# Order of the query blocks in two attention stages of a two-layer hybrid trunk on one Trainium2 core: 0, 1, 2, 3 becomes 0, 2, 1, 3 in the first layer

## The chip, the cores and the metric

The kernel runs on one core of one Trainium2 chip. The metric is the device time of one execution in microseconds (us); lower is better. A core has TensorE (PE, matrix products), VectorE (DVE), ScalarE (ACT) and GpSimd (POOL), each with its own in-order instruction stream, and DMA queues that are issued here by SyncE (SP) and POOL. The engines wait for each other only at semaphores.

## The reference, cut to what matters

Two layers work on 256 latent tokens and 256 context tokens of width 1024. In each layer three attentions stand side by side: differential attention (called a here), windowed grouped attention with a sink (b), and latent attention (c). The latent queries see latent and context keys, the context queries see context keys alone. Context queries exist only in the first layer, since the last layer's context output is not needed.

```python
def diff_attend(q, k, v, lam):
    s = jnp.einsum('bqhnd,bkhnd->bhnqk', q, k, preferred_element_type=jnp.float32) / math.sqrt(DIFF_D)
    p = jax.nn.softmax(s, axis=-1)
    a = p[:, :, 0] - lam * p[:, :, 1]
    return jnp.einsum('bhqk,bkhe->bqhe', a.astype(v.dtype), v)
...
        ya, yb, yc = mix_latent(q_x, kv_x, kv_c, lam, win_sink[l], band_mask, key_valid)
...
        if not last:
            q_c = mixer_q(pc, mla_q_norm_g[l], mla_w_uq[l], None)
            ca, cb, cc = mix_context(q_c, kv_c, lam, win_sink[l])
```

## The kernel before, in words

All 512 tokens stand as columns: blocks 0 and 1 of 128 are latent, blocks 2 and 3 are context. `keys` gives the first key block that a query block sees: blocks 0 and 1 take all 512 keys, blocks 2 and 3 only the last 256. A unit of attention is one pair of heads (in mode a the two halves of a differential head) with one block of 128 queries. `ph.units` lists the units; in the first layer modes a and b have eight head pairs with four blocks each, 32 units. Below, a "long" unit has 512 keys and a "short" one has 256, and a "head" is a run of four units. In the last layer these modes have two blocks each, both long, and mode c has its own list.

Each engine runs a generator over steps s, and each step has two halves, A and B. What a step does:

- PE: in A `turn(s, 0)` transposes the probabilities of unit s into the one PSUM bank TURN (L936); in B come `scores(s + 3)` (L919; in mode b with two mask products at L923 for long units), in mode b `turn(s, 1)`, in mode a `turn_output` (L967, once a head, at the first unit two heads later), and `weighted(s - 1)`, the product with the values (L957).
- ACT: in A `output(b)` (L744, once a head) and `turned_copy(s, 0)` (L732), which empties the TURN bank; in B, in mode b, `turned_copy(s, 1)`, then in mode a `inverse` and `back` (L769, once a head), and last `exp(s + 3)` (L723, two exponentials with their row sums).
- DVE: in A `normalize(s + 1)` (L825 to L828 in mode a, L831 to L834 in mode b) and in mode a once a head `squares` (L841 to L845) and `factor` (L851 to L857); in B `biases(s + 3)`, whose row maximum is L807.
- POOL: in mode a once a head the scaling at L1001.

`turn` needs the TURN bank emptied by the copy before it, and the probabilities normalized; `turn_output` needs the copy of its own step; `scores(u)` needs the score banks freed by `exp(u - 2)`, since there are two pairs of banks, used in turns (u % 2).

Between the halves PE also works on large products with weights that stream in (the gates, the latent projections, the merge of branch a). Each group of weights has two parts: a first one of 16 products (L2187, L2188; called a large tick below) and a second one of 8 (L2195; a small tick). ACT splits off the high part of the weights (L1234), DVE the low part (L1614), and one of them takes the finished tile out of PSUM. In both stages there are 28 such ticks, dealt out evenly over the halves by count, with no regard to the size of a unit:

```python
    parts = [3] + [1] * (2 * ph.steps)
    whole, so_far, out = sum(parts), 0, []
    for part in parts:
        so_far += part
        out.append(so_far * ticks // whole)
```

Mode a has 38 steps (79 parts) and mode b has 34 (71 parts).

Of the kernel before, what the change touches and what calls it, by code (L numbers as in the profile page):

```python
# [157 lines left out]
def make_plan():  # L158
# [139 lines left out]
    for ph in plan:  # L298
        ph.g, ph.n, ph.half, ph.at, ph.heads = g, n, pairs, dict(at), heads
        if ph.kind == "v":  # L300
            ph.banks = TOKEN_BANKS[(ph.src, ph.first)]
            ph.bank_used = []
            for tile, b in enumerate(ph.banks):
                ph.bank_used.append(token_tiles.get(b, 0))
                token_tiles[b] = at.get("vk", 0) + tile + 1
        pairs += ph.groups * ph.iters if ph.tiles == 2 * ph.groups else 0
        g += ph.groups * ph.iters
        if ph.head:
            assert n % BANKS == 0
            n += BANKS if ph.kind == "ffn_in" else 0  # L310
            heads += ph.kind == "ffn_in"
        else:
            n += ph.tiles * ph.iters
        if ph.kind == "attn":
            rows = ph.nq // P
            ph.units = [(b, t) for b in range(4 if ph.mode == "c" else 8) for t in range(rows)]
            ph.per_block = 2 if ph.mode == "c" else rows
            ph.outputs = len(ph.units) // ph.per_block
            u, turns = len(ph.units), 1 if ph.mode == "a" else 2
            ph.adds = {"score": u, "bias": u, "exp": u, "prob": u, "turned": u * turns, "pt": u * turns, "pv": u,  # L320
                       "yraw": ph.outputs}
            if ph.mode == "a":
                ph.adds.update(ysq=8, yln=8, yinv=8, yfactor=8, yscaled=8, yturned=8, yback=8)
            if ph.mode != "b":
                ph.adds.update(yhi=ph.outputs, ylo=ph.outputs)
            ph.steps = u + {"a": 6, "b": 2, "c": 3}[ph.mode]
        for k, v in ph.adds.items():
            at[k] = at.get(k, 0) + v
# [12 lines left out]

def build(nc, io, silu_rows, gate_rows, x_kept, out):
    plan, all_groups = make_plan()
    lambda_init = [0.8 - 0.6 * float(np.exp(-0.3 * l)) for l in range(LAYERS)]

# [2149 lines left out]
```

## Time and profile before

| | |
|---|---|
| median of 3 runs | 2784.97 us (2782.69 to 2791.33) |
| the profiled execution, its own time | 2787.24 us |
| its span, first to last instruction | 2785.6 us |
| PE busy | 2698.2 us, 97% of the span |
| DVE, ACT, POOL busy | 63%, 45%, 8% |
| mean granted clock of TensorE | 0.991 |
| chain that ended last | PE 85%, DVE 9%, ACT 3% |

The span is shorter than the execution's own time by 1.6 us, which lies around it. Busy shares are means over stages. The two stages of the change lie at about 612 to 771 us (first layer, mode a) and 771 to 950 us (first layer, mode b).

### The profile page before, as it was taken

To read this page: it belongs to the slowest core of one execution; us is meant where nothing else is said; L and a number is where in the kernel's file an instruction comes from. 1 tells how busy PE (TensorE), PEld (TensorE's weight loads), DVE (VectorE), ACT (ScalarE), POOL (GpSimd) and SP (SyncE) were. 2 spreads that over 40 slices of the span, in tenths; PEclk is the share of its full clock that TensorE was granted. 3 is DMA by queue.
4 is the path that set the end of the run, shared out by engine and by line. 5 is a ranking of instruction groups with operands and counts; after the bars stand their busy time and mean duration, and the time that the engine had idled before them with its cause. 6 is when DMAs were issued, how large, how long until landed. Compare 5 with 4: busy or idle time off the path is not lost.

```text
span 2785.6 us, 42026 instructions
## 1 busy us (share of the span) xinstructions
PE 2698.2 (97%) x15406; PEld 2259.9 (81%) x15406; DVE 1743.5 (63%) x2891; ACT 1244.0 (45%) x2212; POOL 218.9 (8%) x302
## 2 busy tenths in 40 slices
PE   8999999999999999999999999999999989998998
PEld 6888898876666776788888898888988777868996
DVE  7777376666755443358676385773677886645764
ACT  3222355236555434445222353222553576555543
POOL 0000010110100000011010000010102110000000
PEclk9999999999999999999999999999999999999999
DMA  7555356421111221145455455553555322425654
GB/s 282 180 198 184 99 175 224 145 86 39 46 46 39 69 84 49 53 152 182 165 191 167 118 173 177 193 191 109 158 186 176 118 76 69 125 76 159 226 181 152
DMA packets 105634, 384.42 MB, mean 138 GB/s; under 512 B 12049, under 2 KB 12321, under 8 KB 103569
## 3 DMA queue, kind: packets, MB, share of 16 engines
q1 hardware_dynamic: 85250, 303.34, 33.8%
q0 software_dynamic: 20240, 79.14, 8.7%
q8 instruction: 92, 1.51, 0.2%
q14 instruction: 52, 0.43, 0.1%
HBM read 379.27 MB, written 3.16 MB: 137 GB/s over the span
## 4 chain that ended last, share of the span: by engine, by line
PE 85%; DVE 9%; ACT 3%; DMA 1%; issue 1%; POOL 0%; SPq 0%; DVEq 0%; ACTq 0%; POOLq 0%
PE ps L2187 22%; PE ps L2195 22%; PE ps L2188 22%; PE ps L957 3%; PE ps L936 3%; DVE wlo L1614 2%; PE ps L919 2%; PE ps L2251 1%; PE ps L2253 1%; PE ps L2248 1%; PE ps L909 1%; DVE mx L807 1%; ACT prob L723 1%; PE ps L2127 1%; PE ps L2278 1%
## 5 line engine op out<-in xcount | busy, mean ns | idle before, releaser
L1614 DVE TENSOR_TENSOR wlo<-raw,whi 128x1024 fp32r<-128x1024 f32 x570 | 696.1, 1229 | 425.4 <-ACT whi L1234 424.5
L2187 PE MATMUL ps<-xhi,whi 128*128 128x512 f32 (+1 forms) x2432 | 820.8, 352 | 6.1 <-DVE xlo L1805 5.3
L1234 ACT ACTIVATE whi<-raw 128x1024 fp32r<-128x1024 f32 x570 | 602.8, 1058 | 501.4 <-PE ps L2195 411.5
L2188 PE MATMUL ps<-xlo,whi 128*128 128x512 f32 (+1 forms) x2432 | 813.5, 349 | 0.0
L2187 PEld LDWEIGHTS ps<-xhi,whi 128*128 128x128 f32 x2432 | 462.5, 190 | 70.6 <-DVE xlo L1805 6.5
L2188 PEld LDWEIGHTS ps<-xlo,whi 128*128 128x128 f32 x2432 | 462.6, 190 | 57.4
L2195 PE MATMUL ps<-xhi,wlo 128*128 128x512 f32 (+1 forms) x2432 | 505.4, 350 | 2.5 <-DVE wlo L1614 2.5
L2195 PEld LDWEIGHTS ps<-xhi,wlo 128*128 128x128 f32 x2432 | 399.4, 190 | 60.5 <-DVE wlo L1614 3.1
L1944 DVE SCALAR_TENSOR_TENSOR work<-ada,work 128x1024 f32<-128x1024 f32 x256 | 299.4, 1220 | 5.9 <-DMA ada<-in_ada_rows 5.9
L807 DVE TENSOR_REDUCE mx<-ps 128x2 f32<-128x1024 f32 (+1 forms) x120 | 125.2, 1045 | 196.1 <-PE ps L915 81.9
L2187 PE MATMUL ps<-ghi,whi 128*128 128x256 f32 (+1 forms) x792 | 233.5, 320 | 0.1
L2188 PE MATMUL ps<-glo,whi 128*128 128x256 f32 (+1 forms) x792 | 232.4, 318 | 0.0
L1524 ACT ACTIVATE ghi<-tmp 128x512 f32 (+2 forms) x88 | 51.0, 579 | 344.2 <-DVE tmp L2026 344.2
L2026 DVE TENSOR_TENSOR tmp<-tmp,ps 128x512 f32<-128x512 f32 (+1 forms) x88 | 54.7, 622 | 181.8 <-PE ps L2195 181.8
L2187 PEld LDWEIGHTS ps<-ghi,whi 128*128 128x128 f32 x792 | 150.8, 190 | 11.5 <-issue 0.8
L2188 PEld LDWEIGHTS ps<-glo,whi 128*128 128x128 f32 x792 | 150.8, 190 | 10.4
L2195 PE MATMUL ps<-ghi,wlo 128*128 128x256 f32 (+1 forms) x792 | 141.7, 319 | 3.5 <-DVE wlo L1614 3.5
L2195 PEld LDWEIGHTS ps<-ghi,wlo 128*128 128x128 f32 x792 | 118.1, 190 | 14.5 <-DVE wlo L1614 4.1
L936 PE MATMUL ps<-ident,prob 128*128 128x128 f32 x640 | 106.9, 282 | 22.2 <-ACT turned_b L732 8.6
L936 PEld LDWEIGHTS ps<-ident,prob 128*128 128x128 f32 x640 | 72.6, 142 | 54.1 <-issue 28.1
L1107 POOL DMA_DIRECT2D ada<-in_ada_rows x128 | 68.7, 537 | 607.8 <-DVE work L1944 604.9
L723 ACT ACTIVATE prob<-ps,mx 128x512 f32<-128x512 f32 (+1 forms) x144 | 87.4, 613 | 58.3 <-DVE mx L807 53.0
(253 smaller groups left out, 3394.5 us busy)
## 6 DMA issues: line engine op xcount, KB each, us to landing
raw<-in_ffn_in SPq DMA_DIRECT2D x192, 512.0 KB, 4.7
ada<-in_ada_rows POOLq DMA_DIRECT2D x128, 512.0 KB, 4.0
raw<-in_merge SPq DMA_DIRECT2D x96, 512.0 KB, 3.4
raw<-in_ffn_out SPq DMA_DIRECT2D x72, 512.0 KB, 3.5
raw<-in_v_a SPq DMA_DIRECT2D x32, 512.0 KB, 4.2
raw<-in_qk_a SPq DMA_DIRECT2D x32, 512.0 KB, 3.5
raw<-in_ffn_out SPq DMA_DIRECT2D x36, 384.0 KB, 3.1
raw<-in_out_rows SPq DMA_DIRECT2D x22, 512.0 KB, 4.4
```

The costliest lines, as they stand in the source:

```text
L723: last = act.activation(prob(u)[:, n, 0:nk], ps[:, SCORE + 2 * e + n, 0:nk], ACT.Exp, bias=shift[:, e, n:n + 1], accum_out=sm[:, r, n:n + 1])
L807: largest = dve.tensor_reduce(mx[:, e, :], ps[:, SCORE + 2 * e:SCORE + 2 * e + 2, 0:nk], AX_X, ALU.max, negate=True)
L919: last = pe.matmul(o, q[half, b, cols], k[half, kb, ks], start=True, stop=not masked)
L936: last = pe.transpose(ps[:, TURN, cs], prob(u)[:, n, cs], ident[:, :])
L957: last = pe.matmul(ps[rows, OUT, to:to + P], a, w, start=kc == kc0, stop=kc == T // P - 1)
L1107: pool.dma_start(ada[:, slot, :], src).then_inc(ada_loaded[slot], 16)
L1234: act.activation(whi[:, g.ring(SPLIT), :], raw[:, g.ring(RAW), :], ACT.Copy).then_inc(hi_ready, 1)
L1614: dve.tensor_tensor(wlo[:, g.ring(SPLIT), :], raw[:, g.ring(RAW), :], whi[:, g.ring(SPLIT), :].bitcast(F32), ALU.subtract).then_inc(lo_rea ...
L1944: dve.scalar_tensor_tensor(products[:, s, :], ada[:, slot, :], 1.0, c_all[:, s * D:(s + 1) * D], ALU.mult, ALU.mult, accum_out=to).then_in ...
L2187: pe.matmul(o, w, hi[:, first + c, ph.span], start=start, stop=False)
L2188: pe.matmul(o, w, lo[:, first + c, ph.span], start=False, stop=False)
L2195: last = pe.matmul(ps[:, n.ring(BANKS), ph.span], wlo[:, s, col:col + P], hi[:, first + c, ph.span], start=False, stop=stop)
```

## The change

In the first layer's modes a and b the list of units takes a head's blocks in the order 0, 2, 1, 3. Long and short units then take turns, where before two long ones were followed by two short ones. Every engine follows the same list; no operation is added or removed, and the dealing of the ticks stays.

```diff
         if ph.kind == "attn":
             rows = ph.nq // P
-            ph.units = [(b, t) for b in range(4 if ph.mode == "c" else 8) for t in range(rows)]
+            order = (0, 2, 1, 3) if rows == 4 and ph.mode != "c" else range(rows)
+            ph.units = [(b, t) for b in range(4 if ph.mode == "c" else 8) for t in order]
```

## Rows read from the trace of the kernel before

**Rows 1.** Busy us by stretch: PE, PEld, DVE, ACT, POOL, clock, DMA share, GB/s

```profile
612.00:771.00 159.00, 148.30 (x776) 106.22 (x775) 112.57 (x286) 96.97 (x244) 20.88 (x18) 0.99 0.14 44
771.00:950.00 179.00, 169.41 (x1074) 117.44 (x1073) 93.36 (x246) 96.96 (x261) 0.00 (x0) 0.98 0.14 42
```

**Rows 2.** Timeline of PE in mode a: start, duration, instruction, idle before

```profile
627.10 1.13 PE L919 MATMUL ps<-qk_a 64*128 64x512 f32 x4
628.16 1.16 PE L957 MATMUL ps<-v_a,turned_a 128*128 128x128 f32 x8
629.16 0.38 PE L936 MATMUL ps<-ident,prob 128*128 128x128 f32 x2
...
669.92 0.70 PE L919 MATMUL ps<-qk_a 64*128 64x256 f32 x4
670.56 0.71 PE L957 MATMUL ps<-v_a,turned_a 128*128 128x128 f32 x4
671.11 0.60 PE L936 MATMUL ps<-ident,prob 128*128 128x128 f32 x4
671.63 0.70 PE L919 MATMUL ps<-qk_a 64*128 64x256 f32 x4
673.01 0.63 PE L967 MATMUL ps<-ident,tmp 128*128 128x128 f32 x4 [0.67 <-issue]
```

**Rows 3.** Timeline of DVE in the same place: a long and a short maximum

```profile
666.21 1.22 DVE L807 TENSOR_REDUCE mx<-ps 128x2 f32<-128x1024 f32 x1
...
670.67 0.69 DVE L807 TENSOR_REDUCE mx<-ps 128x2 f32<-128x512 f32 x1 [1.27 <-PE ps L919]
```

**Rows 4.** Timeline of ACT in the same place: exponentials and the copies behind them

```profile
667.46 0.69 ACT L723 ACTIVATE prob<-ps,mx 128x512 f32<-128x512 f32 x1 [0.60 <-DVE mx L807]
...
668.80 0.39 ACT L732 ACTIVATE turned_a<-ps 128x256 f32<-128x256 f32 x1
...
671.40 0.47 ACT L723 ACTIVATE prob<-ps,mx 128x256 f32<-128x256 f32 x1 [1.27 <-DVE mx L807]
...
672.32 0.59 ACT L732 ACTIVATE turned_a<-ps 128x512 f32<-128x512 f32 x1
```

**Rows 5.** Timeline of PE, mode a: further waits of PE

```profile
624.71 0.63 PE L936 MATMUL ps<-ident,prob 128*128 128x128 f32 x4 [1.21 <-ACT turned_a L732]
...
689.55 0.63 PE L967 MATMUL ps<-ident,tmp 128*128 128x128 f32 x4 [1.51 <-issue]
...
739.63 0.63 PE L936 MATMUL ps<-ident,prob 128*128 128x128 f32 x4 [1.00 <-DVE prob L828]
...
747.41 1.13 PE L957 MATMUL ps<-v_a,turned_a 128*128 128x128 f32 x8 [0.77 <-ACT tmp L744]
```

**Rows 6.** Timeline of PE, mode b: its waits, and one pair of mask products

```profile
784.01 0.91 PE L936 MATMUL ps<-ident,prob 128*128 128x128 f32 x4 [1.69 <-ACT turned_b L732]
...
802.65 0.41 PE L936 MATMUL ps<-ident,prob 128*128 128x128 f32 x2 [1.38 <-ACT tmp L732]
...
827.86 0.63 PE L936 MATMUL ps<-ident,prob 128*128 128x128 f32 x4 [0.72 <-ACT turned_b L732]
...
851.35 0.63 PE L936 MATMUL ps<-ident,prob 128*128 128x128 f32 x4 [0.19 <-ACT turned_b L732]
...
885.02 0.66 PE L936 MATMUL ps<-ident,prob 128*128 128x128 f32 x4 [0.55 <-DVE prob L834]
...
898.09 0.44 PE L923 MATMUL ps<-mask_r,ident_r 128*128 128x128 f32 x2
898.89 0.41 PE L936 MATMUL ps<-ident,prob 128*128 128x128 f32 x2 [0.36 <-ACT turned_b L732]
```

**Rows 7.** Busy time by stretch, columns as in rows 1

```profile
784.00:792.00 8.00, 7.21 (x23) 4.64 (x24) 3.03 (x9) 2.72 (x8) 0.00 (x0) 0.57 0.22 68
764.00:772.00 8.00, 5.86 (x22) 4.71 (x22) 4.53 (x5) 3.27 (x5) 3.75 (x2) 0.79 0.34 103
...
672.00:692.00 20.00, 17.55 (x93) 11.05 (x90) 16.00 (x41) 14.74 (x40) 2.31 (x2) 1.00 0.09 27
```

## The prediction

> **What bounds the kernel now.** I read the page first: PE is busy for 97% of the span and makes up 85% of the chain that ended last, so only time in which PE waits, or in which its clock is low, can be won or lost. Then I read the busy time by stretch for the two stages of the change. In mode a PE is busy for 148.30 of 159 us, in mode b for 169.41 of 179 us [rows 1]. That leaves 10.7 and 9.6 us of idle PE, 20.3 us in all, or 0.7% of the kernel; DVE and ACT are busy for 52% to 71% of either stage. The change gives PE exactly the same products, so its busy time stays, and everything that can happen is a redistribution of these 20.3 us. A difference of 0.3% (8.4 us), about what a measurement of this kernel can tell from no change, would take away two fifths of them, or add as much.
>
> Then I went through PE's timeline of both stages and put each wait to its step. Mode a has 13 waits that add up to 10.5 us, mode b some 15 that add up to 9.4 us. They fall into few kinds, of which the rows show one or two each [rows 2, 5, 6].
>
> **Prices.** From start to start in one timeline, PE takes for a long unit 1.06 us of scores and 1.00 of values, for a short one 0.64 and 0.55 [rows 2]; a turn takes 0.52 long and, by its busy time of 0.38 against 0.60, some 0.3 short [rows 2]. The maximum takes 1.22 against 0.69 us [rows 3], the two exponentials 1.34 (667.46 to 668.80) against 0.92 (671.40 to 672.32), and the copy 0.59 against 0.39 [rows 4]. So a long unit's chain "scores, maximum, exponentials, copy" is longer than a short one's by 0.42 + 0.53 + 0.42 + 0.20 us, and its cover on PE changes by 0.42 (scores, in mode b with about 0.4 more for the mask products of 0.44 [rows 6]), 0.45 (values) and 0.2 (turn).
>
> **The mechanism.** A copy of unit s stands on ACT behind the exponentials of unit s + 2. PE's next instruction into the bank TURN waits for that copy, and is covered by what PE does from scores(s + 2) on: values of s - 2, turn of s, scores of s + 3, values of s - 1, and any tick in between. The order of sizes decides whether a long chain meets short cover. The ticks I counted from the rule that deals them. In mode a three halves in a row always have at least one. In mode b the window that decides the second turn (half B before and half A of its step) is empty at six steps: 3, 8, 13, 17, 22 and 27. The trace has a wait at four of these, of 1.38, 0.72, 0.36 and again 1.38 us (steps 3, 8, 22, 27; the second 1.38 is like the first) [rows 6], and none at 13 and 17. That the rule finds the places is why I trust the differences below more than a new estimate of each wait.
>
> **Mode b, by term.**
> - Steps 3 and 27 (fourth unit of a head): before, long exponentials, then short scores as cover. After, the exponentials are of a short unit, 0.95 us less, and the scores ahead are long with mask, 0.8 more. 1.38 goes to nothing, twice: -2.8.
> - Step 8 (first unit): the exponentials ahead become long, +0.95, and the values in the window long, -0.45: 0.72 becomes 1.2, +0.5.
> - Step 22 (third unit): its copy becomes long, +0.2, and the scores short without mask, +0.8: 0.36 becomes 1.35, +1.0.
> - A long unit's second copy covered by a short unit's values costs 0.19 where no tick follows [rows 6]. That was so for first units only (four times, one of them shown). After, third units meet it too, at five of their steps without a tick in half B (2, 6, 10, 26, 30): 5 x 0.19 = +0.95.
> - The 0.55 us wait for DVE at step 20 [rows 6] goes: the maximum ahead of the normalization becomes short (0.53 less) and PE's cover long. -0.55.
> - The ramp: unit 2 becomes long. Scores(1) is now shorter by what scores(2) is longer, so scores(2) ends when it did, but its maximum and exponentials, +0.95, stand ahead of the first copy. The wait of 1.69 [rows 6] becomes some 2.6: +0.9.
>
> Sum for b: -2.8 + 0.5 + 1.0 + 0.95 - 0.55 + 0.9 = 0.0 us.
>
> **Mode a, by term.**
> - The ramp, by the same account: 1.21 [rows 5] becomes some 2.1, +0.9.
> - `turn_output` waits for the copy of its own step, with the exponentials of the third unit ahead of it. That unit becomes long: chain +0.95, cover +0.45 (its values). It waited three times, 0.67 at step 12 [rows 2], 1.51 at step 16 [rows 5], and once more, between these two in size, at step 24; each grows by 0.5: +1.5. At steps 8, 20 and 28 a large tick lies in the window and covers it, before and after.
> - The first values of a head wait for `output`; three times, up to 0.77 [rows 5]. The turn ahead of them is now short, 0.25 less cover each: +0.75.
> - Step 28: the 1.00 at 739.63 [rows 5]. DVE had a long maximum behind the squares, ACT the long exponentials behind that, and the copy last. Unit 29 becomes short, chain -0.95, while the cover stays in sum (scores and values of one unit shorter, of the next one longer). -0.95.
> - Four waits of 0.42 for `back` and the wait at the tail have the same sizes on both sides and stay.
>
> Sum for a: 0.9 + 1.5 + 0.75 - 0.95 = +2.2 us.
>
> Nothing is moved across a DMA queue: the weights' loads wait for the low split at their own place in the list of groups, ticks keep their halves, and DMA is at 14% in both stages [rows 1]. Layer two and mode c keep their lists.
>
> **The sum** is +2.2 us: 2789.4 against the profiled execution's own 2787.24, which lies 2.3 us above the median of the runs. Against the median of 2784.97 it is 2787.2; I forecast 2787.
>
> **What I could not price.** In mode b six windows of first and third units hold a single small tick, which covers 1.9 us but brings ACT a tile to take out between exponentials and copy. Such a window could let through from nothing up to the 0.5 us by which step 8 grows: 0 to 3 us; I take 0, because the trace shows no wait above 0.2 at such a window before. Downwards, the five additions of mode a could be hidden behind ticks that now fall differently in time: 0 to -3.
>
> **The clock.** At 784 to 792 us the granted clock is 0.57, at 764 to 772 us 0.79, so part of each stretch ran at 1.2 GHz instead of 2.4. The first comes right behind the ramp's wait of 1.69 and has 0.79 us of idle PE itself, the second holds 2.14 us of idle PE (8.00 less 5.86) [rows 6, 7]. Half rate for (1 - 0.57) x 2 x 8 = 6.9 us costs 3.4 us, the other (1 - 0.79) x 8 = 1.7. At 672 to 692 us waits of 0.67, 0.26 and 1.51 left it at 1.00 [rows 7]. After the change I expect 2.1 us at the ramp of a and 2.0 at step 16: two new places near the size that went with a drop. I take none of them as happening, and put one into the range, two or more into a rival.
> The Trainium skill (page "TensorE: Matmul & The Clock Gate", section "A second HAM failure mode: psum-queue depth-cycling") says that small idle times of PE between groups of matmuls, if frequent, make the clock swing between its two levels. The stretch at 672 to 692 does not agree, with its three waits at full clock. By that rule the change, which makes more and smaller waits, would lose at the clock what it keeps in waits; it is the rival below that ends slower.
>
> **Rivals.**
> - Even steps win (faster). Alternation makes PE's and DVE's work per step rise and fall together, and DVE's backlog behind the squares, which I let count only at step 28, may have fed more waits than I put down. If half of the idle between ramp and tail went (13 of the 20 us lie there), the kernel would gain 6 to 7 us more than my sum: 2781; with all of it 2774. For it: two of three large waits in b vanish by my own account. Against it: in mode b long copies meet short cover at twice as many places. To be faster by over 0.3% it must take nearly two thirds of the inner waits. 0.08.
> - The clock falls (slower). The longer ramps and step 16 each bring a stretch at 1.2 GHz. One costs 1.7 to 3.4 us; with two and the unpriced windows 2.2 + 2 x 3.4 + 1.5 = 10.5: 2795. It decides from two drops of the larger size on. 0.13.
> - The edit does nothing beyond noise (all terms hidden by ticks): 2785. 0.19, within the same verdict as the forecast.
> - The forecast, a few waits exchanged for others: 0.60.
>
> Faster 0.08, within 0.3% 0.79, slower 0.13. The range reaches from most additions hidden (2.2 - 3 - 3 = -4) to one clock drop and the unpriced windows (2.2 + 3.4 + 3 = +8.6): 2781 to 2793.
>
> **What would show it.** PE's busy time in each stage stays within 2 us apart from the clock. The waits of 1.38 in mode b are gone, two of over 1 us stand at steps 8 and 22, the 0.19 waits double, both ramps wait longer by about 0.9, L967 waits longer, and step 28 of mode a does not wait. The prediction is wrong if either stage changes by over 5 us, if the clock falls in mode a before its tail, or if anything after 950 us changes by more than runs differ.

## The result and the profile after

The changed kernel takes 2789.97 us (median of 20 runs, 2786.85 to 2795.07), the kernel before 2784.56 (20 runs). The ratio is 1.0018 with a 95% interval of 1.0012 to 1.0025: by this ratio slower by 5.0 us (3.3 to 7.0), clear of noise, and inside the 0.3% that the prediction counted as the same. The forecast was 2787, or 2.2 us more than before.

The two profiled executions alone would have hidden this. That of before had its own time of 2787.24 us, above its median, that of the changed kernel 2787.41, below its median; their spans are 2785.6 and 2785.7 us. So I compare waits and clock one by one, not the spans.

PE's timeline of the changed kernel, mode a, at each wait (columns as in [rows 2]; below the insertion all line numbers are one higher):

```profile
625.25 0.41 PE L937 MATMUL ps<-ident,prob 128*128 128x128 f32 x2 [2.16 <-ACT turned_a L733]
...
644.30 1.13 PE L958 MATMUL ps<-v_a,turned_a 128*128 128x128 f32 x8 [0.51 <-ACT tmp L745]
...
675.80 0.63 PE L968 MATMUL ps<-ident,tmp 128*128 128x128 f32 x4 [1.18 <-issue]
...
692.56 0.63 PE L968 MATMUL ps<-ident,tmp 128*128 128x128 f32 x4 [1.51 <-issue]
...
728.00 0.63 PE L968 MATMUL ps<-ident,tmp 128*128 128x128 f32 x4 [1.00 <-issue]
...
749.24 1.13 PE L958 MATMUL ps<-v_a,turned_a 128*128 128x128 f32 x8 [0.99 <-ACT tmp L745]
```

The ramp (the first steps of a stage, in which its pipeline fills) waited 1.21 and now waits 2.16 [rows 5]. The first head's end waits 1.18 in place of 0.67 [rows 2], the next still 1.51 [rows 5], and the third 1.00 as before. The first values of a head wait 0.99 where they waited 0.77 [rows 5], and likewise 0.22 more at two other heads. The wait of 1.00 at step 28 [rows 5] has gone: no line of the changed timeline answers to it.

The same for mode b:

```profile
785.58 0.63 PE L937 MATMUL ps<-ident,prob 128*128 128x128 f32 x4 [2.76 <-ACT turned_b L733]
786.98 0.66 PE L937 MATMUL ps<-ident,prob 128*128 128x128 f32 x2 [0.78 <-ACT turned_b L733]
...
827.89 0.63 PE L937 MATMUL ps<-ident,prob 128*128 128x128 f32 x4 [1.37 <-ACT turned_b L733]
...
851.76 0.41 PE L937 MATMUL ps<-ident,prob 128*128 128x128 f32 x2 [0.19 <-ACT turned_b L733]
...
872.99 0.41 PE L937 MATMUL ps<-ident,prob 128*128 128x128 f32 x2 [0.47 <-ACT tmp L733]
...
899.47 0.63 PE L937 MATMUL ps<-ident,prob 128*128 128x128 f32 x4 [1.37 <-ACT turned_b L733]
```

The ramp has grown from 1.69 to 2.76 (its second wait is 0.78 in both). Both waits of 1.38 and the one of 0.55 are gone; 0.72 and 0.36 have become 1.37 each [rows 6]. Of the small ones of 0.19 there are nine where there were four, and one of 0.47 is new.

Added up, PE's waits in mode a go from 10.5 to 11.6 us, in mode b from 9.3 to 10.0: +1.8 us. Of this the ramps make 0.95 and 1.07, all the rest together -0.2.

Busy time by stretch of the changed kernel (columns as in [rows 1]):

```profile
612.00:771.00 159.00, 147.22 (x772) 104.92 (x771) 110.29 (x285) 96.22 (x243) 19.07 (x16) 0.99 0.14 44
771.00:950.00 179.00, 168.28 (x1075) 117.14 (x1074) 94.22 (x247) 96.75 (x262) 1.81 (x1) 0.99 0.13 43
...
784.00:792.00 8.00, 5.64 (x20) 3.75 (x20) 4.16 (x11) 3.83 (x13) 0.00 (x0) 0.79 0.23 68
764.00:772.00 8.00, 5.86 (x29) 4.59 (x28) 5.86 (x13) 3.77 (x7) 2.79 (x2) 1.00 0.22 66
624.00:632.00 8.00, 6.75 (x30) 4.13 (x30) 4.58 (x9) 4.41 (x13) 0.00 (x0) 0.79 0.21 67
```

PE is busy 1.1 us less in either window. That is close to the idle that has come by the waits (1.1 and 0.7); the windows lie at fixed times and the stages shift a little in them, so the waits are the better measure. The clock shows something new: it is 0.79 at 624 to 632 us, right behind the 2.16 us wait of mode a's ramp, where the trace of before has 1.00:

```profile
624.00:632.00 8.00, 7.29 (x41) 4.95 (x42) 5.96 (x13) 5.47 (x17) 0.00 (x0) 1.00 0.23 69
```

At 764 to 772 it is 1.00 this time, against 0.79 in [rows 7], although PE waits 2.14 us there in both. At 784 to 792 it is 0.79 against 0.57. So the clock cost this execution of the changed kernel 3.4 us between 600 and 960 us (two stretches of 8 us at 0.79, 1.7 us each) and the profiled execution of before 5.1. In this pair the clock gives back most of what the waits cost: from the first scores of mode a to the turn behind the last large wait of mode b are 320.50 us before (615.81 to 936.31) and 320.97 after (615.39 to 936.36).

A single profile of each can't say what the clock does on the mean. I added up (1 - clock) x length in stretches of 4 us over all 14 traces. Between 600 and 960 us it is 0 to 5.1 us, from there to PE's last product 8.5 to 19, and before 600 us, where all kernels do the same, 6.8 to 10.2. Two traces can thus differ by 3.4 us of clock where no edit reaches, as much as the effect that is looked for here. So the mean clock over many runs, in the table below, has to carry the argument.

### The profile page after: what moved, and what is told of

It reads as the page before. It is cut to its first block, busy times and chain, and to the rows that moved or that the text cites. A ratio compares the mean times of both kernels' runs of the same rounds, so it can differ in the third digit from the quotient of the medians.

```text
span 2785.7 us, 42026 instructions
## 1 busy us (share of the span) xinstructions
PE 2697.5 (97%) x15406; PEld 2260.0 (81%) x15406; DVE 1742.9 (63%) x2891; ACT 1243.5 (45%) x2212; POOL 219.6 (8%) x302
## 3 DMA queue, kind: packets, MB, share of 16 engines
q8 instruction: 92, 1.51, 0.2%
## 4 chain that ended last, share of the span: by engine, by line
PE 86%; DVE 8%; ACT 3%; issue 1%; DMA 1%; POOL 0%; SPq 0%; DVEq 0%; ACTq 0%; POOLq 0%
PE ps L2188 23%; PE ps L2196 22%; PE ps L2189 22%; PE ps L958 4%; PE ps L937 3%; PE ps L920 2%; DVE wlo L1615 2%; PE ps L2252 1%; PE ps L2254 1%; PE ps L2249 1%; PE ps L910 1%; PE ps L2279 1%; PE ps L2128 1%; PE ps L2280 1%; PE ps L2276 1%
```

## The experiments

All were timed in five rounds, 11 or 12 runs against 33 or 35 of the kernel before on the same chip. The first four rows share one chip and one set of runs of before, and so do the next four and the last four; between these groups ratios can be compared, and times can't. "Clock" is the mean granted clock of all runs of the kernel, beside that of before; the spans are means of the same runs. (1 - clock) x span is the time that running at half rate costs; one thousandth is 2.8 us.

| kernel | ratio (95%) | mean span less that of before | clock, that of before |
|---|---|---|---|
| changed_again | 1.0015 (1.0006 to 1.0024) | +4.0 us | 0.9891, 0.9906 |
| a_alone | 1.0006 (0.9997 to 1.0015) | +1.8 | 0.9895, 0.9906 |
| b_alone | 1.0003 (0.9994 to 1.0012) | +1.4 | 0.9898, 0.9906 |
| first_head_old | 0.9992 (0.9983 to 1.0001) | -2.1 | 0.9913, 0.9906 |
| first_head_new | 1.0018 (1.0010 to 1.0027) | +4.8 | 0.9893, 0.9907 |
| short_first | 0.9999 (0.9990 to 1.0008) | -1.1 | 0.9918, 0.9907 |
| ramp_tick_old | 0.9997 (0.9989 to 1.0006) | -1.1 | 0.9907, 0.9907 |
| ramp_tick_new | 0.9991 (0.9981 to 1.0001) | -1.6 | 0.9910, 0.9907 |
| after_filled | 1.0006 (0.9997 to 1.0015) | +1.7 | 0.9914, 0.9913 |
| before_filled | 1.0005 (0.9996 to 1.0014) | +0.6 | 0.9916, 0.9913 |
| b_rest_new | 0.9996 (0.9987 to 1.0004) | -1.7 | 0.9918, 0.9913 |
| b_rest_new_filled | 0.9988 (0.9979 to 0.9997) | -2.5 | 0.9923, 0.9913 |

**The change once more, and by mode.** The edit is the condition of the new order:

```diff
-            order = (0, 2, 1, 3) if rows == 4 and ph.mode != "c" else range(rows)
+            order = (0, 2, 1, 3) if rows == 4 and ph.mode == "a" else range(rows)
```

and `ph.mode == "b"` for the other one.

> The changed kernel once more, beside the parts of it on one chip. Theory one (the waits of the forecast, +1.9 us in the profile, and besides them a clock that falls more often behind the longer ramps): 2 to 7 us above the kernel before, with a mean granted clock about 0.001 lower. The rival, that the waits alone make the difference, expects +2 and an equal clock. A rival of chance expects no difference.

> The new order in mode a alone. Theory one: the waits of mode a add 2.0 us (ramp +0.95, head ends +1.0), and the ramp's wait of 2.16 us brings a clock at 1.2 GHz behind it that costs 1.7 us: 2 to 4 us slower. The rival that mode b carries the difference expects under 1 us.

> The new order in mode b alone. Theory one: the waits of mode b stay in sum (ramp +1.07; the two of 1.38 go, two of 1.37 come at steps 8 and 22 in place of 0.72 and 0.36; the small ones of 0.19 double), so within 1.5 us of the kernel before. The rival that the clock behind mode b's ramp carries the difference expects 3 us or more.

The loss is there again, 1.0015, and so is the lower clock, by 0.0015. Neither mode alone is told apart from no change; the two mean spans, +1.8 and +1.4, add up to most of the +4.0, and both clocks are lower (by 0.0011 and 0.0008). That both modes have a part in it is likely, and not shown: the interval of either reaches to 3.3 us or more. a_alone came out a little below the 2 to 4 us that were expected, and the fall of the clock behind mode a's ramp, which the expectation counted on, is missing in its trace. The +1.0 at head ends that I wrote for mode a was too high: by the waits it is +0.2 net (10.5 to 11.65 us with the ramp).

**The first head alone, and all but the first.**

```diff
-            ph.units = [(b, t) for b in range(4 if ph.mode == "c" else 8) for t in order]
+            ph.units = [(b, t) for b in range(4 if ph.mode == "c" else 8) for t in (order if b else range(rows))]
```

The counterpart has `(range(rows) if b else order)`.

> The new order in both modes for heads 1 to 7, the old one for the first head. Theory one: the ramps' waits are 1.21 and 1.69 us again, 2.0 us less than with the change, and what the clock loses behind them is as before: 0 to 2 us above the kernel before. The rival that the inner waits or anything behind 950 us carry the difference expects the changed kernel's 4 to 5 us.

> The new order in the first head alone, the old one in heads 1 to 7: the counterpart of the run with the first head in the old order. Theory: the ramps alone (waits 2.16 and 2.76 us in place of 1.21 and 1.69, and the clock behind them) carry the loss, so 3 to 7 us slower than before, at a mean clock about 0.0015 lower. The rival that the ramp counts only together with the new order of the other heads expects under 2 us.

The loss goes with the first head. With the new order in seven of eight heads and the old ramp, 0.9992: below the changed kernel's 1.0018, with intervals that do not meet. With the new order in the first head alone, 1.0018, all of the loss. first_head_old had been expected 0 to 2 us above the kernel before; its mean span is 2.1 us below, with a ratio that is not told apart from 1, equal waits (19.8 us) and a clock 0.0007 higher. So some 2 of the 7 us between this pair lie there, and not in the loss of the change. PE's waits at the ramps, of the first kernel and then of the second:

```profile
628.28 0.63 PE L937 MATMUL ps<-ident,prob 128*128 128x128 f32 x4 [1.20 <-ACT turned_a L733]
...
785.88 0.63 PE L937 MATMUL ps<-ident,prob 128*128 128x128 f32 x4 [1.69 <-ACT turned_b L733]
```

```profile
625.68 0.41 PE L937 MATMUL ps<-ident,prob 128*128 128x128 f32 x2 [2.16 <-ACT turned_a L733]
...
786.07 0.63 PE L937 MATMUL ps<-ident,prob 128*128 128x128 f32 x4 [2.77 <-ACT turned_b L733]
```

The waits themselves differ by 2.0 us; the times of the two kernels by 1.0018 - 0.9992, or 7 us. Their clocks differ by 0.0020. The busy time by stretch just behind the ramps, first_head_old and then first_head_new, shows that of these two traces only the second lost clock there:

```profile
624.00:632.00 8.00, 6.80 (x36) 4.09 (x35) 5.52 (x13) 6.83 (x21) 0.00 (x0) 1.00 0.10 23
780.00:796.00 16.00, 13.53 (x81) 9.53 (x80) 9.66 (x29) 10.47 (x30) 0.00 (x0) 1.00 0.11 34
```

```profile
624.00:632.00 8.00, 6.32 (x26) 3.75 (x26) 4.61 (x9) 4.41 (x15) 0.00 (x0) 0.79 0.21 67
780.00:796.00 16.00, 12.45 (x67) 8.20 (x66) 9.49 (x25) 7.84 (x25) 0.00 (x0) 0.89 0.12 34
```

**A short unit first.** The order is (2, 0, 3, 1), so the unit whose exponentials stand ahead of the first copy is short, as before the change, and so is the first copy. The edit puts `(2, 0, 3, 1)` in place of `(0, 2, 1, 3)`.

> The alternation with a short unit first (2, 0, 3, 1). Theory: unit 2, whose exponentials stand ahead of the first copy, is short again, and the first copy is short too, so the ramps wait about 1.0 and 1.5 us: 0 to 3 us faster than before. The rival that alternation itself loses expects the changed kernel's +4.

Its ramps wait 0.78 and 0.90 us, its other waits more than before (20.7 us in all against 19.8), and its time is level, 0.9999, where 0 to 3 us less had been expected. Alternation as such does not lose: the interval ends at 1.0008, below the changed kernel's. A long third unit at the ramp does. A shorter ramp alone did not win either, since the other waits grew.

**A tick moved into the ramp.**

```diff
-    parts = [3] + [1] * (2 * ph.steps)
+    parts = [3] + [3 if ph.layer == 0 and ph.mode != "c" else 1] + [1] * (2 * ph.steps - 1)
```

> The old order, with the first small tick moved from half A of step 1 to half A of step 0 in both stages. Theory: it covers the ramps' waits of 1.21 and 1.69 us with 1.9 us of products and the clock falls less often behind them: 2 to 6 us faster than before. The rival that a tick taken from a later step leaves a wait there of the same size expects 0.

> The new order with the same move of the first small tick. Theory: the ramps' waits of 2.16 and 2.76 us shrink to some 0.2 and 0.8, and the clock stays: 1 to 5 us faster than before, so 5 to 9 below the changed kernel. The rival that the new order loses elsewhere expects it to stay above the kernel before.

In the old order the ramps' 1.21 and 1.69 us are gone, but the later ticks have moved too, and one of the holes took a new wait:

```profile
692.18 0.66 PE L936 MATMUL ps<-ident,prob 128*128 128x128 f32 x4 [2.46 <-DVE prob L828]
```

Behind it the clock falls too: the stretch of 688 to 704 us has 0.89, which costs 1.8 us. At the end 0.9997, 0.8 us, where 2 to 6 had been expected: the rival was right there, for the most part. In the new order the ramps wait 0.31 and 0.92, and the ratio falls from 1.0018 to 0.9991, with intervals that do not meet: 7.5 us, of which the waits explain 2.6 (21.6 to 19.0 us). Its mean clock is 0.0003 above that of before where changed_again's is 0.0015 below; that makes 5.0 us, so the two together fit the 7.5. Its own trace does not show this: in it the clock fell at the tail of mode a, and also behind mode b's ramp, with waits of only 0.92 and 0.78 us there:

```profile
784.00:792.00 8.00, 7.22 (x26) 4.89 (x26) 2.73 (x8) 3.27 (x9) 0.00 (x0) 0.79 0.23 68
```

**The ramps filled with products that nobody reads.** This keeps the waits for ACT and takes most of PE's idle in them away. The edit (with 6, 2 and 8 for the new order; 4, 2 and 6 for the old one):

```diff
+            def fill(count):
+                for _ in range(count if ph.layer == 0 else 0):
+                    pe.matmul(ps[:, OUT, 0:P], ident[:, :], ident[:, :], start=True, stop=True)
...
             for s in range(ph.steps):
+                if s == 1 and ph.mode != "c":
+                    fill(6 if ph.mode == "a" else 2)
                 if s < len(units):
                     turn(s, 0)
                 yield
                 if s + 3 < len(units):
                     scores(s + 3)
+                if s == 0 and ph.mode == "b":
+                    wait(pe, done["yraw"], base(ph, "yraw"))
+                    fill(8)
```

> The changed kernel with products that nobody reads (identity times identity, 128 columns, about 0.26 us each, into the output bank before its first use) in the waits of the ramps: 6 in the 2.16 us of mode a, 8 and 2 in the 2.76 and 0.78 us of mode b. The turns behind them still wait for the same copies, so the waits cost what they did. Theory one (some 2 us of the loss are waits, the rest is the clock that falls when PE idles there): the clock stays at 1.00 behind both ramps, and the kernel is 1 to 3 us below the changed one, so 1 to 3 above the kernel before or level with it. The rival that the loss is waits alone expects the changed kernel's +4 to +5.

> The kernel before with the same products in its shorter ramps: 4 in the 1.21 us of mode a, 6 and 2 in the 1.69 and 0.78 us of mode b. Theory: the clock loss of up to 3.4 us behind mode b's ramp, which came in part of the executions, goes: 1 to 3 us faster. The rival that the clock does not hang on the idle of the ramp expects 0.

PE's timeline at the ramp of mode a in after_filled:

```profile
625.00 1.13 PE L920 MATMUL ps<-qk_a 64*128 64x512 f32 x4
626.06 0.66 PE L937 MATMUL ps<-ident,prob 128*128 128x128 f32 x4
626.65 0.70 PE L920 MATMUL ps<-qk_a 64*128 64x256 f32 x4
627.29 1.60 PE L974 MATMUL ps<-ident 128*128 128x128 f32 x12
629.51 0.41 PE L937 MATMUL ps<-ident,prob 128*128 128x128 f32 x2 [0.62 <-ACT turned_a L733]
```

The turn at 629.51 starts 9.85 us after the first scores of the stage (619.66), to the hundredth as in changed_again (616.24 to 626.09), so the filling has neither shortened nor lengthened the wait. The stretches behind the ramps:

```profile
624.00:632.00 8.00, 7.38 (x41) 4.90 (x41) 6.01 (x12) 5.76 (x18) 0.00 (x0) 1.00 0.00 1
780.00:796.00 16.00, 14.89 (x93) 10.41 (x92) 10.99 (x27) 8.82 (x27) 0.00 (x0) 1.00 0.10 34
```

The clock stays at 1.00 behind both, and the mean clock of the runs is that of before (0.9914 against 0.9913) instead of 0.0015 below it. In this trace it does fall behind the 2.13 us of idle at the tail of mode a, where the changed kernel's trace has 1.00:

```profile
768.00:776.00 8.00, 5.87 (x22) 4.43 (x21) 5.05 (x8) 3.27 (x5) 3.75 (x2) 0.79 0.29 83
```

So a filled ramp does not keep the clock up everywhere in the stage. What is left is +1.7 us of mean span, the size of the waits (+1.8). The ratio, 1.0006, lies 3 us below the changed kernel's, though the edges of the two intervals meet (up to 1.0015, from 1.0012).

before_filled missed: 1.0005, where I had expected 1 to 3 us to be won. The clock is at 1.00 behind both ramps in its profile (and 0.79 at the tail of mode a), but over its runs it is only 0.0004 above that of before, unrounded. A gain of over 1.1 us lies outside the 95% interval. So the falls behind the old ramps cost less, on the mean, than the one trace of before suggested, or they move elsewhere.

**The version that the experiments point to.** The new order in mode b alone, heads 1 to 7; and this with 4, 6 and 2 filling products at the ramps and 6 in the wait of 2.14 us at the tail of mode a.

> The new order only where it won by the waits: mode b, heads 1 to 7. By the waits of the profiles: two of 1.38 and one of 0.55 go, 0.72 and 0.36 become 1.37 twice, some seven small ones of 0.19 and one of 0.47 come: about 0.5 to 1.5 us less. Expected 0 to 3 us faster than before, too little to be told apart from nothing with certainty.

> The same, with the filled ramps of the kernel before and 6 such products in the 2.14 us that PE waits at the tail of mode a. Theory: the clock stays at 1.00 from 600 to 960 us in all executions: 2 to 5 us faster than before, the best of all. The rival that the clock falls elsewhere instead expects it level with the run without filling.

The first is not told apart from before (0.9996). I had expected 0.5 to 1.5 us less of waits; by its trace it is 0.2 (19.7 against 19.8). The second is faster, 0.9988 (0.9979 to 0.9997), 3.3 us, inside what was expected and the lowest of all ratios. It is the best of twelve, and its interval ends just below 1, so it wants a second measurement; the clock is highest too, 0.9923. The intervals of the two overlap widely, so it is not shown that the filling made the difference.

## Why the prediction was right, and where its sizes were off

The waits were predicted term by term and mostly came so. The time fell into the range because this had room for one fall of the clock, and the verdict "within 0.3%" held because that band is wider than the whole loss. The prediction also took 0.3% for about the least that can be told from no change; 20 runs told 0.18%.

**The bound and the prices** held. PE's work is the same, the changes sit in its waits, and the ramp, the two 1.38s, steps 8 and 22, the 0.55 and the 0.19s each moved as the differences of long and short said: forecast 2.1 and 2.6 for the ramps, measured 2.16 and 2.76; 1.2 and 1.35 for steps 8 and 22, measured 1.37 and 1.37; five more of the 0.19s forecast, five came, at the steps named. Step 28 of mode a lost its 1.00, and `output` costs 0.22 more three times, where 0.25 was forecast.

**The term "turn_output +0.5 at three steps"** was off at two of them: only step 12 grew. The rows of ACT in the changed kernel at step 24 show the exponentials late and already behind a late maximum:

```profile
724.96 0.69 ACT L724 ACTIVATE prob<-ps,mx 128x512 f32<-128x512 f32 x1 [1.82 <-DVE mx L808]
...
726.30 0.59 ACT L1302 ACTIVATE x<-ps 128x512 f32<-128x512 f32 x1
726.78 0.63 ACT L1329 ACTIVATE lhi<-lat 128x512 fp32r<-128x512 f32 x1
727.30 0.60 ACT L733 ACTIVATE turned_a<-ps 128x512 f32<-128x512 f32 x1
```

From the start of scores(26), at 721.86, to the exponentials are 3.10 us, before the change 2.65 (719.74 to 722.39): 0.45 more, not 0.42 + 0.53. The maximum had not waited for the scores but for DVE's own queue, so longer scores were cover and no part of the chain. There the chain grew by 0.87 us (the 0.45 and 0.42 more of exponentials) and the cover by 0.42 + 0.45. I had let the chain start at the end of the scores everywhere. Step 16 is the same case: from the start of scores(18) to the exponentials 2.32 us before (685.63 to 687.95) and 2.77 after (687.76 to 690.53), again 0.45 more. At step 12 the maximum does wait for the scores (1.27 in [rows 3]), and there the forecast's 0.5 came. The term was 1.5 and measured 0.5.

**Mode b's sum of 0.0** measured +0.7: steps 8 and 22 a little larger, the ramp 1.07 for 0.9, and a wait of 0.47 that no term had. It stands at the second turn of step 17 (872.99), one of the two windows without a tick for which the trace of before showed no wait. The prediction let it stay so. In the changed kernel DVE and ACT show why it came:

```profile
869.26 0.69 DVE L1663 SCALAR_TENSOR_TENSOR merged<-x,ps 128x512 f32<-128x512 f32 x1 [0.56 <-ACT x L1272]
869.86 0.68 DVE L808 TENSOR_REDUCE mx<-ps 128x2 f32<-128x512 f32 x1
...
870.97 0.20 ACT L722 ACTIVATE se<-sd 128x2 f32<-128x2 f32 x1 [0.43 <-DVE sd L814]
```

By these rows ACT, behind the now long exponentials of unit 18, comes late to its work on the large product's tile (L1272 at 868.59, before at 867.34), DVE waits for that with the merging, the maximum of unit 19 starts 1.24 us behind its scores where it was 0.78 before, and the exponentials and the copy follow late. The six windows with a single small tick, which the prediction could not price, brought nothing above 0.2.

**Waits in all:** forecast +2.2, measured +1.8. This close agreement is in part luck: mode a was forecast at +2.2 and measured +1.1, mode b at 0.0 and measured +0.7, and the two errors have opposite signs.

**The clock** is the term that was mis-sized. The prediction took no extra fall as happening and put one into the range. Measured are 5.0 us of loss (3.3 to 7.0) with 1.8 of waits, so about 3.2 us (1.5 to 5.2) come on top. By its own sign, "if the clock falls in mode a before its tail", the prediction is wrong here: the trace of the changed kernel has 0.79 at 624 to 632 us. The experiments tie the extra loss to PE's idle at the ramps, foremost by the mean clocks: 0.0015 and 0.0014 below that of before with the long ramps (changed_again, first_head_new), and level with it or above wherever a kernel with alternating units has old, shorter, covered or filled ramps (first_head_old, short_first, ramp_tick_new, after_filled). The profiles, one execution of each kernel, agree in the main: the clock fell behind mode a's ramp in 3 of 4 kernels with its wait of 2.16 us (not in a_alone), in none of 4 with 1.21 (before, b_alone, first_head_old, b_rest_new); behind mode b's ramp in 4 of 4 with about 2.76, in 2 of 4 with 1.69; in none of the 6 filled ramps; but also behind mode b's ramp of ramp_tick_new, with 0.92 and 0.78. That it is the idle and not the length of the wait is what after_filled speaks for: its turns start as late as in changed_again and its mean clock is level with that of before. Its time makes it likely and does not prove it, since the edges of the intervals meet. Mode a's ramp was named as one of two places for this. The other, step 16 with 2.0 us, never came to that size.

Between the ramps and the tails, with some 20 waits of 0.19 to 1.51 us, the changed kernel's clock stays at 1.00 in this trace; its falls between 600 and 960 us come behind single waits of 2.16 and 2.76 us. One run speaks the other way: first_head_new also fell at 924 to 932 us, where the largest wait of PE nearby is 1.38 us (at 926). By the Trainium skill (page "TensorE: Matmul & The Clock Gate", section "A second HAM failure mode: psum-queue depth-cycling") frequent small idle times make the clock swing; the trace of the changed kernel does not bear that out at these sizes.

**The rivals.** "Alternation wins" fell: the inner waits change by 0.2 us. "The clock falls" is half true: its mechanism is there, with about 3.2 us on top of the waits and not the two falls of 3.4 us each that it had assumed. "All hidden" is excluded by the interval.

**Open:** the waits and the clock together would make first_head_new less first_head_old 2.2 us of waits and 5.6 of clock, and 7 are measured (0.0026, between two groups of runs); the split between them hangs on a clock that is recorded to a thousandth (2.8 us). Why before_filled won nothing, why first_head_old lies below its expectation, and whether falls behind 950 us, which lie differently in each profile, shift with the ramps, is not settled. The mean clock is that of the whole execution, so no run shows directly that the 3.2 us are lost right behind the ramps.

## What to carry to other kernels

In a software pipeline the order of unequal units matters most where it is filled: here all of the loss came with a long unit whose softmax stands ahead of the first result's copy. Count the inner waits as well, since short_first had the shortest ramps of the plain orders and still did not win. When a term is costed by the difference of two sizes, look first at what the chain really waits for at that place; work that another engine's queue hides is cover and not chain. Where PE sits idle for about 2 us, price the clock behind it as well as the wait, and judge it over many runs: a single profile of each kernel here showed equal spans with the clock's loss at different places.

## What the runs showed of the hardware that I had not expected

The same 2.14 us of idle at the tail of mode a was followed by a clock of 0.79 over 8 us in the trace of before and by 1.00 in that of the changed kernel, so the fall is not a function of the wait's length alone. Over the traces this wait of 2.13 to 2.17 us was followed by a lower clock in 6 of 12 (before, a_alone, b_alone, ramp_tick_new, after_filled, before_filled), and in none of the three whose clock had fallen behind mode a's ramp. Where the clock fell between 600 and 960 us it lost about 1.7 us, or twice that.
